# Sums of squares over each head: one product in full fp32, or two single-pass products of rounded squares and their rests

## The chip, the cores and the metric

The kernel runs on one core of a Trainium2 chip. The metric is the device time of one execution in microseconds; less is better. The program is laid out by hand: every engine (TensorE, ScalarE, VectorE, GpSimd, and SyncE for most loads) has its own list of instructions, and semaphores between the lists say who waits for whom.

## The reference, cut to what matters

Two transformer blocks follow each other. The first has two layers over 512 latent tokens and 256 context tokens, each with projections, two attentions, a short convolution, a merge and an expert stage; the second has one layer. The part that the change touches is the normalisation of every head of the queries and keys of the first block, over 64 numbers:

```python
def rmsnorm(x, g):
    x32 = x.astype(jnp.float32)
    y = x32 * lax.rsqrt(jnp.mean(x32 * x32, axis=-1, keepdims=True) + EPS)
    return (y * g.astype(jnp.float32)).astype(x.dtype)

def q_heads(p_q, qg, n_heads, n_kv, rope):
    B, n, _ = p_q.shape
    q = rmsnorm(p_q.reshape(B, n, n_heads, HEAD_DIM), qg)
    if rope is not None:
        q = apply_rope(q, *rope)
    ...
```

`kv_heads` does the same for the keys. Latent tokens are turned by the rope after it; context tokens are not. In layer 1 the context needs its keys and values only, not its queries.

## The kernel before, in words

Activations stand with features on the 128 partitions and tokens along the columns. Every dense product is computed in about fp32 precision from single-pass products (type `F32R`): ScalarE rounds the weights of a piece (`act_high`, line 556, tile `wh`), VectorE subtracts to get the rest (`dve_low`, line 565, tile `wl`), the activations exist as `xh` and `xl` in the same way, and TensorE sums three products per block of 128 inputs (`pe_linear3`, line 592). Weights come from DRAM into six half slots of a ring; `wh` and `wl` have two halves each.

The queries and keys of a layer are ten tiles of 128 features (two heads each): `("r", 0)` and `("r", 1)` are keys, the other eight are queries. A tile has T columns (`rope_T`): 768 in layer 0; in layer 1 768 for the two key tiles and 512 for the queries. A projection is 24 products, each as one instruction of 512 columns or as two of 512 and 256. After it, per tile n:

- ScalarE (`act_rope_in`) copies the result out of PSUM with the gain (line 897) and squares it (line 899). The scratch buffers `work[n % 2]` and `work[2 + n % 2]` hold the two.
- TensorE (`pe_head_sums`, line 889) multiplies the squares with `bones`, a constant 128x128 matrix of two blocks of ones, which puts each head's sum on all its partitions. The operands are fp32, and the program shows each instruction as two in the profile. I call this head sum n.
- ScalarE (`act_rope_norm`) takes Ln (line 904) and Exp (line 906) of it, each with a table load ahead; this gives the factor 1/rms.
- VectorE (`dve_rope`) shuffles halves (line 918), multiplies by the sine (line 920), adds GpSimd's cosine part (lines 911 and 924), and multiplies by the factor (line 927).

The order is fixed by the code. TensorE: projection n, in layer 0 then two modulation products (`pe_mod`, line 665, small products that prepare scales and shifts of later stages), then head sum n-1. After projection 9 come head sum 8 and head sum 9, and then the convolution's projections. ScalarE at tile n: the weights' rounding for tile n+1, then `act_rope_in` of n, then `act_rope_norm` of n-1. VectorE at tile n: the weights' rest for tile n+1, then `dve_rope` of n-1. The unit after tile 9 is the first projection of the convolution, and after that its second. `Seen` leaves out waits that an earlier wait of the same engine covers.

Of the kernel before, what the change touches and what calls it, by code (L numbers as in the profile page):

```python
# [6 lines left out]
F32 = mybir.dt.float32  # L7
BF16 = mybir.dt.bfloat16
F32R = mybir.dt.float32r
U32 = mybir.dt.uint32  # L10
ALU = mybir.AluOpType
ACT = mybir.ActivationFunctionType
# [206 lines left out]
def segs(T):  # L219
    return [(0, 512), (512, T)] if T > 512 else [(0, T)]  # L220
# [22 lines left out]
def build(nc, I, cst, cmask, crope, at, out):  # L243
    ctx = ExitStack()
    with ctx:
        def sb(name, cols, dt=F32):
            return ctx.enter_context(nc.sbuf_tensor(name, [128, cols], dt))
# [9 lines left out]
        R1, R2 = 12288, 18432  # L257
        tmp_at = -(-nc.sbuf_base // 32) * 32
        tmp = sb("tmp", 5632)
        C = sb("consts", cst.shape[1])  # L260
        K = lambda n: C[:, at[n][0]:at[n][0] + at[n][1]]
        MB = sb("maskb", NMASK, BF16)
# [28 lines left out]
        def signals(*names):  # L291
            made = [Signal(sem(n)) for n in names]
            SIG.extend(made)
            return made
# [8 lines left out]
            "d_st", "d_mod", "lo", "d_y", "d_xl", "d_sw", "d_z", "d_s", "d_o", "d_cv", "a_rm", "a_ng", "a_su", "a_rc", "a_tl", "a_ov",  # L303
            "d_wg", "d_xo", "r_dve", "e_hb", "e_ht", "e_st", "d_lz", "d_ff", "d_an", "d_out")
        l_rc, l_na, l_ma, l_an = signals("l_rc", "l_na", "l_ma", "l_an")

        class Mem:
            pass
# [43 lines left out]
        for l in (0, 1):  # L352
# [39 lines left out]
        qol, ocl, brh = (nc.alloc_sbuf_tensor_at(n, [128, c], F32R, offset=arena_at + 4 * o)[:, :].rearrange("p (c t) -> p c t", t=T0)  # L392
                         for n, o, c in (("qol", 6144, 6144), ("ocl", R2, 3072), ("brh", R2 + 3072, 3072)))
        GX = gx[:, :].rearrange("p (g t) -> p g t", g=8)
        YX = [[[y[:, 1024 * j:1024 * j + 1024] for j in (0, 1)] for y in ys] for ys in ((y0, y1), (y2, y3))]
        L_ = [AR(R2 + 768 * i, 768) for i in range(4)]
        affT = aff[:, 0:96].rearrange("p (t e) -> p t e", t=6)
# [160 lines left out]
        def dve_low(e, X, u):  # L558
            if u >= len(X.units):
                return  # L560
            m = MD[int(X.key[1])]
            for q, (s, srcs, many, kind, what, arrived) in split_pieces(X, u):
                e.wait_ge(*hi.at(X.key, q))
                o = 1024 * (q % 2)
                e.tensor_tensor(in_heads(X, u, m.WL[:, o:o + many]), heads_of(X, u, halves.aps[s], many),  # L565
                                in_heads(X, u, m.WH[:, o:o + many].bitcast(F32)), ALU.subtract).then_inc(*lo.up(X.key, q))
# [229 lines left out]
        def dve_start(e):  # L796
            e.memset(rows, 0.0).then_inc(*d_st.up("st", "zero"))
            e.memset(ones[:, :], 1.0).then_inc(*d_st.up("st", "ones"))
            e.memset(eps[:, :], EPS).then_inc(*d_st.up("st", "eps"))
            e.memset(cs[:, :], 0.0).then_inc(*d_st.up("st", "cs0"))  # L800
            e.memset(wr[:, 256:272], 0.0).then_inc(*d_st.up("st", "wr0"))
            e.wait_ge(*p_pt.at("st"))
            e.tensor_copy(PT[:, :], bank.of["pt"][:, 0:256]).then_inc(*d_st.up("st", "PT"))
            e.wait_ge(*c_st.at("st", "sig"))
            e.wait_ge(*d_st.at("st", "cs0"))
            e.tensor_tensor(csv[:, :, 0:2], PT[:, 128:144].rearrange("p (w k) -> p k w", w=2),
                            sm[:, 0:16].rearrange("p (w k) -> p k w", w=2), ALU.mult).then_inc(*d_st.up("st", "cs"))
            for k in range(1, KD, 2):
                e.wait_ge(*p_xt.at("st", k))
                e.tensor_copy(XT[:, k, :], bank.of["xt", k][:, 0:T0]).then_inc(*d_st.up("st", "xt", k))  # L810
            e.wait_ge(s_sk, 16)
            e.tensor_scalar(less[:, :], sink[:, :], -1.0, None, ALU.mult).then_inc(*d_st.up("st", "less"))
            e.wait_ge(s_m, 16)
            e.tensor_copy(MB[:, :], AR(R2, NMASK)).then_inc(*d_st.up("st", "mask"))
            dve_mod(e, 0)
# [64 lines left out]
        def rope_T(l, n):  # L880
            return T0 if n < 2 or l == 0 else NX

        def pe_head_sums(e, stage, n, T):
            ps, when = bank.take((stage, "bo", n), c_ln.at(stage, n))
            for w in when:
                e.wait_ge(*w)
            e.wait_ge(*c_sq.at(stage, n))
            for a, b in segs(T):
                i = e.matmul(ps[:, a:b], K("bones"), work[2 + n % 2][:, a:b], start=True, stop=True)
            i.then_inc(*p_bo.up(stage, n))  # L890

        def act_rope_in(e, stage, n, T, M, gain, done, normed):
            ps = bank.of[stage, "r", n]
            e.wait_ge(*done)
            if n > 1:
                e.wait_ge(*d_o.at(stage, n - 2))
            e.activation(work[n % 2][0:M, 0:T], ps[0:M, 0:T], ACT.Copy, scale=gain).then_inc(*c_ev.up(stage, "y", n))
            if normed:
                e.activation(work[2 + n % 2][0:M, 0:T], ps[0:M, 0:T], ACT.Square).then_inc(*c_sq.up(stage, n))

        def act_rope_norm(e, stage, n, T):
            sq = work[2 + n % 2][:, 0:T]
# [5 lines left out]
        def pool_rope(e, stage, n, M, cos):  # L908
            e.wait_ge(*d_sw.at(stage, n))
            y = work[n % 2][0:M, 0:NX]  # L910
            e.tensor_tensor(y, y, cos[0:M], ALU.mult).then_inc(*l_rc.up(stage, n))

        def dve_rope(e, stage, n, T, M, sin, dst, lo_, normed, swap=SWAP16):
            y, sq, z = work[n % 2], work[2 + n % 2], work[4]
            e.wait_ge(*c_ev.at(stage, "y", n))
            if n:
                e.wait_ge(*d_o.at(stage, n - 1))
            e.stream_shuffle(z[0:M, 0:NX], y[0:M, 0:NX], swap).then_inc(*d_sw.up(stage, n))
            e.wait_ge(*d_sw.at(stage, n))
            e.tensor_tensor(z[0:M, 0:NX], z[0:M, 0:NX], sin[0:M], ALU.mult).then_inc(*d_z.up(stage, n))  # L920
            e.wait_ge(*l_rc.at(stage, n))
            e.wait_ge(*d_z.at(stage, n))
            if normed:
                e.tensor_tensor(y[:, 0:NX], y[:, 0:NX], z[:, 0:NX], ALU.add).then_inc(*d_s.up(stage, n))
                e.wait_ge(*d_s.at(stage, n))
                e.wait_ge(*c_ex.at(stage, n))
                e.tensor_tensor(dst, y[:, 0:T], sq[:, 0:T], ALU.mult).then_inc(*d_o.up(stage, n))
            else:
                e.tensor_tensor(dst, y[lo_:M, 0:NX], z[lo_:M, 0:NX], ALU.add).then_inc(*d_o.up(stage, n))
# [68 lines left out]
        def dve_proj(e, l, norm):  # L998
            X = WX[l]
# [10 lines left out]
            for n in range(10):  # L1010
                dve_low(e, X, X.unit["r", n] + 1)
                mods(n)
                if n:
                    dve_rope(e, X.key, n - 1, rope_T(l, n - 1), 128, K("sin1"), dsts[n - 1], 0, True)
            dve_low(e, X, X.unit[CONV[0]] + 1)
            dve_rope(e, X.key, 9, rope_T(l, 9), 128, K("sin1"), dsts[9], 0, True)
            T = T0 if l == 0 else NX
            for j, name in enumerate(CONV):
# [1637 lines left out]
```

## Time and profile before

| | us |
|---|---|
| median of 3 runs | 3527.2 |
| lowest and highest of them | 3522.58 and 3527.33 |
| the profiled execution | 3522.45 |
| its span, first to last instruction | 3520.6 |
| TensorE products busy in it | 3278.1 |
| ScalarE busy | 1004.9 |
| VectorE busy | 1242.5 |

The profile's busy time of TensorE is that of pipelined products, so a product's duration reaches beyond the start of the next one; the distance from one start to the next tells what it occupies. The chain of waits follows the work that ended last back from its end, at each step to what released it. In a timeline a bracket behind a row tells how long the engine was idle before it and what released it. All times of the rows are from the start of the span.

### The profile page before, as it was taken

To read this page: it belongs to the slowest core of one execution; us is meant where nothing else is said; L and a number is where in the kernel's file an instruction comes from. 1 tells how busy PE (TensorE), PEld (TensorE's weight loads), DVE (VectorE), ACT (ScalarE), POOL (GpSimd) and SP (SyncE) were. 2 spreads that over 40 slices of the span, in tenths; PEclk is the share of its full clock that TensorE was granted. 3 is DMA by queue.
4 is the path that set the end of the run, shared out by engine and by line. 5 is a ranking of instruction groups with operands and counts; after the bars stand their busy time and mean duration, and the time that the engine had idled before them with its cause. 6 is when DMAs were issued, how large, how long until landed. Compare 5 with 4: busy or idle time off the path is not lost.

```text
span 3520.6 us, 48007 instructions
## 1 busy us (share of the span) xinstructions
PE 3278.1 (93%) x21250; PEld 2200.8 (63%) x21250; DVE 1242.5 (35%) x1821; ACT 1004.9 (29%) x1571; POOL 221.8 (6%) x142
## 2 busy tenths in 40 slices
PE   6999999999799999989999996988879999989998
PEld 5787667888334343467768882332328766858887
DVE  3335642233401011145563333111125444353333
ACT  3623541122210001037353222000022354342223
POOL 0100000121000000001000220000002010120000
PEclk9999999999799999999999998999999999989999
DMA  7540014221999999743102329999983121323331
GB/s 216 151 143 25 1 49 122 64 61 59 335 398 399 385 350 395 298 64 81 42 1 72 97 90 369 421 421 421 421 327 87 35 58 37 96 60 97 101 96 66
DMA packets 385614, 617.00 MB, mean 175 GB/s; under 512 B 99234, under 2 KB 288896, under 8 KB 360704
## 3 DMA queue, kind: packets, MB, share of 16 engines
q1 hardware_dynamic: 378064, 596.50, 47.9%
q0 software_dynamic: 4384, 15.73, 1.3%
q8 instruction: 168, 2.75, 0.3%
q10 hardware_dynamic: 2960, 1.71, 0.2%
q14 instruction: 38, 0.31, 0.0%
HBM read 606.54 MB, written 7.34 MB: 174 GB/s over the span
## 4 chain that ended last, share of the span: by engine, by line
PE 81%; DMA 10%; DVE 4%; ACT 3%; issue 1%; POOL 0%; ACTq 0%; SPq 0%; DVEq 0%
PE ps L592 32%; PE ps L1844 6%; PE ps L2228 5%; PE ps L1083 4%; DMA ring<-in_w_e_up 4%; PE ps L1172 3%; PE ps L1880 3%; PE ps L1847 3%; DMA ring<-in_w_e_down 3%; PE ps L1133 3%; PE ps L644 3%; PE ps L1347 3%; PE ps L1839 2%; PE ps L613 2%; PE ps L1885 2%; PE ps L1876 2%
## 5 line engine op out<-in xcount | busy, mean ns | idle before, releaser
L592 PE MATMUL ps<-xh,wh 128*128 128x512 f32 x1912 | 638.2, 372 | 19.4 <-DVE xl L2074 9.3
L592 PE MATMUL ps<-xl,wh 128*128 128x512 f32 x1912 | 630.7, 368 | 0.0
L592 PE MATMUL ps<-xh,wl 128*128 128x512 f32 x1912 | 630.2, 368 | 0.0
L565 DVE TENSOR_TENSOR wl<-ring,wh 128x1024 fp32r<-128x1024 f32 (+1 forms) x259 | 333.1, 1287 | 443.0 <-ACT wh L556 441.4
L592 PEld LDWEIGHTS ps<-xh,wh 128*128 128x128 f32 x1912 | 330.6, 189 | 101.3 <-issue 23.8
L556 ACT ACTIVATE wh<-ring 128x1024 fp32r<-128x1024 f32 (+1 forms) x259 | 271.9, 1050 | 421.1 <-PE ps L592 161.7
L592 PEld LDWEIGHTS ps<-xh,wl 128*128 128x128 f32 x1912 | 330.6, 189 | 61.0
L592 PEld LDWEIGHTS ps<-xl,wh 128*128 128x128 f32 x1912 | 330.2, 189 | 58.7 <-issue 0.5
L1844 PE MATMUL ps<-ring,arena 128*32 128x512 f32 x1344 | 177.6, 600 | 0.9 <-ACT arena L1592 0.9
L1839 PE MATMUL ps<-ring,arena 128*64 128x512 f32 x704 | 163.2, 605 | 12.4 <-DMA ring<-in_w_e_up 8.0
L1094 DVE TENSOR_REDUCE sm<-ps 128x2 f32<-128x1536 f32 (+3 forms) x96 | 142.3, 1482 | 42.0 <-PE ps L1083 41.6
L1083 PE MATMUL ps<-arena 64*128 64x256 f32 (+3 forms) x800 | 150.9, 451 | 2.6 <-DVE arena L1043 1.8
L1112 ACT ACTIVATE tmp<-ps,sm 128x768 f32<-128x768 f32 (+3 forms) x176 | 132.7, 763 | 46.5 <-DVE sm L1097 39.0
L1133 PE MATMUL ps<-consts,tmp 128*128 128x128 f32 x832 | 126.8, 284 | 20.5 <-DVE arena L1189 12.2
L2005 DVE SCALAR_TENSOR_TENSOR y<-ps,aff,y 128x1024 fp32r<-128x1024 f32 x16 | 20.5, 1284 | 306.9 <-ACT y L1936 306.9
L1471 POOL TENSOR_TENSOR arena<-arena,tmp 128x768 f32<-128x768 f32 (+1 forms) x32 | 65.8, 2059 | 980.5 <-DVE tmp L1429 980.5
L1133 PEld LDWEIGHTS ps<-consts,tmp 128*128 128x128 f32 x832 | 88.3, 141 | 59.0 <-issue 21.8
L1839 PEld LDWEIGHTS ps<-ring,arena 128*64 128x64 f32 x704 | 48.4, 138 | 115.5 <-issue 80.4
L1876 PE MATMUL ps<-ring,arena 128*64 128x512 f32 x360 | 93.7, 596 | 21.7 <-DMA ring<-in_w_e_down 13.7
L1172 PE MATMUL ps<-arena 128*64 128x256 f32 (+1 forms) x896 | 99.6, 368 | 14.6 <-DVE arena L1156 14.6
L1156 DVE COPY arena<-ps 128x512 f32<-128x512 f32 (+1 forms) x136 | 87.2, 657 | 69.9 <-PE ps L1133 69.9
L1083 PEld LDWEIGHTS ps<-arena 64*128 64x128 f32 (+1 forms) x800 | 86.8, 187 | 38.0 <-issue 28.4
(277 smaller groups left out, 4437.1 us busy)
## 6 DMA issues: line engine op xcount, KB each, us to landing
ring<-in_w_e_gate SPq DMA_DIRECT2D x87, 1024.0 KB, 19.7
ring<-in_w_e_up SPq DMA_DIRECT2D x85, 1024.0 KB, 20.2
ring<-in_w_e_down SPq DMA_DIRECT2D x85, 1024.0 KB, 20.7
ring<-in_w_in SPq DMA_DIRECT2D x112, 512.0 KB, 3.9
ring<-in_w_ada SPq DMA_DIRECT2D x96, 512.0 KB, 4.9
arena<-in_w_e_up SPq DMA_DIRECT2D x43, 1024.0 KB, 17.7
arena<-in_w_e_down SPq DMA_DIRECT2D x43, 1024.0 KB, 20.1
arena<-in_w_e_gate SPq DMA_DIRECT2D x41, 1024.0 KB, 20.4
```

What stands on the lines that cost most here:

```text
L556: e.activation(in_heads(X, u, m.WH[:, o:o + many]), heads_of(X, u, halves.aps[s], many), ACT.Copy).then_inc(*hi.up(X.key, q))
L565: e.tensor_tensor(in_heads(X, u, m.WL[:, o:o + many]), heads_of(X, u, halves.aps[s], many), in_heads(X, u, m.WH[:, o:o + many].bitcast(F32 ...
L592: i = e.matmul(ps[0:M, a:b], w[:, k, 0:M], h[:, k, a:b], start=k == 0 and p == 0, stop=k == 7 and p == 2)
L1083: x = e.matmul(ps[:, col:col + k.shape[-1]], q, k, start=first, stop=last, skip_group_check=True)
L1094: e.tensor_reduce(mx, A.units(i, A.scores(i)), AX, ALU.max).then_inc(*a_rm.up(A.stage, i))
L1112: e.activation(dst[:, u], src[:, u], ACT.Exp, bias=A.small(i, 1)[:, u:u + 1], scale=s["scale"], accum_out=A.small(i, 2)[:, u:u + 1]).then_ ...
L1133: x = e.transpose(ps[:, 128 * c:128 * c + 128], src[:, u, 128 * b:128 * b + 128], ident)
L1172: e.matmul(ps[r0:r0 + 64, q0:q1], v, pt, start=x == 0, stop=x == len(pv) - 1, skip_group_check=True)
L1839: i = e.matmul(pa[64 * h:64 * h + 64, 512 * w:512 * w + 512], rows_of(1, kk, x, 0, 64), W[:, k, 512 * h:512 * h + 512], start=kk == 0, sto ...
L1844: e.matmul(pa[64 * h + g:64 * h + g + 32, 512 * w:512 * w + 512], rows_of(0, kk, x, g, g + 32), W[:, k, 512 * h:512 * h + 512], start=kk = ...
L1876: i = e.matmul(ps[64 * x:64 * x + 64, 512 * h:512 * h + 512], HT2[p % 2][:, x, k % 4, k // 4, :], w, start=k == 0, stop=k == 7)
L2228: i = e.matmul(ps[:, n:n + 512], ff_part(h, f)[c], w[:, 0, n:n + 512], start=f == 0 and p == 0, stop=f == 31 and p == 2, skip_group_check= ...
```

## The change

The squares are split as the weights are: a rounded part and a rest, both of type `F32R`, and the sum over each head becomes two single-pass products, one of either part, added up in PSUM. `bones` is cast to `F32R` in place once, at the start, by VectorE. ScalarE makes the rounded part by a Copy into a new tile `sqh`; there is one such tile, so the Copy of tile n waits for head sum n-1 (`p_bo`). VectorE makes the rest in the place of the squares (`dve_square_low`, tile `sql`). Head sum n waits for that subtraction (`d_sl`) and no more for the Square (`c_sq`).

```diff
...
+        bones = nc.alloc_sbuf_tensor_at("bonesr", [128, 128], F32R, offset=consts_at + 4 * at["bones"][0])[:, :]
+        sqh = nc.alloc_sbuf_tensor_at("sqh", [128, 768], F32R, offset=tmp_at + 4 * 4352)[:, :]
+        sql = [nc.alloc_sbuf_tensor_at(f"sql{i}", [128, 768], F32R, offset=tmp_at + 4 * 768 * (2 + i))[:, :] for i in (0, 1)]
...
             e.wait_ge(*c_st.at("st", "sig"))
+            e.tensor_copy(bones, K("bones")).then_inc(*d_st.up("st", "bones"))
             e.wait_ge(*d_st.at("st", "cs0"))
...
-            e.wait_ge(*c_sq.at(stage, n))
-            for a, b in segs(T):
-                i = e.matmul(ps[:, a:b], K("bones"), work[2 + n % 2][:, a:b], start=True, stop=True)
+            e.wait_ge(*d_st.at("st", "bones"))
+            e.wait_ge(*d_sl.at(stage, n))
+            for p, part in enumerate((sqh, sql[n % 2])):
+                for a, b in segs(T):
+                    i = e.matmul(ps[:, a:b], bones, part[:, a:b], start=p == 0, stop=p == 1)
             i.then_inc(*p_bo.up(stage, n))
...
                 e.activation(work[2 + n % 2][0:M, 0:T], ps[0:M, 0:T], ACT.Square).then_inc(*c_sq.up(stage, n))
+                if n:
+                    e.wait_ge(*p_bo.at(stage, n - 1))
+                e.wait_ge(*c_sq.at(stage, n))
+                e.activation(sqh[:, 0:T], work[2 + n % 2][:, 0:T], ACT.Copy).then_inc(*c_sh.up(stage, n))
...
+        def dve_square_low(e, stage, n, T):
+            sq = work[2 + n % 2][:, 0:T]
+            e.wait_ge(*c_sh.at(stage, n))
+            e.tensor_tensor(sql[n % 2][:, 0:T], sq, sqh[:, 0:T].bitcast(F32), ALU.subtract).then_inc(*d_sl.up(stage, n))
...
                 if n:
+                    dve_square_low(e, X.key, n - 1, rope_T(l, n - 1))
                     dve_rope(e, X.key, n - 1, rope_T(l, n - 1), 128, K("sin1"), dsts[n - 1], 0, True)
             dve_low(e, X, X.unit[CONV[0]] + 1)
+            dve_square_low(e, X.key, 9, rope_T(l, 9))
             dve_rope(e, X.key, 9, rope_T(l, 9), 128, K("sin1"), dsts[9], 0, True)
```

Three places in the order of the engines follow. On ScalarE in layer 1 a query tile's work stood like this (`d_o` is VectorE's last multiplication, `dn` a projection's end, `p_bo` a head sum, `s_h5` a load):

```order
L897 ACTIVATE tmp<-ps,PT 128x512 [waits d_o,dn]
L899 ACTIVATE tmp<-ps 128x512
L904 ACT_TABLE_LOAD
L904 ACTIVATE tmp<-ps,eps 128x512 [waits p_bo]
L906 ACT_TABLE_LOAD
L906 ACTIVATE tmp<-tmp 128x512 [waits c_ln]
L556 ACTIVATE wh<-ring 128x1024 [waits s_h5]
```

and now:

```order
L905 ACTIVATE tmp<-ps,PT 128x512 [waits d_o,dn]
L907 ACTIVATE tmp<-ps 128x512
L911 ACTIVATE sqh<-tmp 128x512 [waits c_sq,p_bo]
L916 ACT_TABLE_LOAD
L916 ACTIVATE tmp<-ps,eps 128x512
L918 ACT_TABLE_LOAD
L918 ACTIVATE tmp<-tmp 128x512 [waits c_ln]
L561 ACTIVATE wh<-ring 128x1024 [waits s_h5]
```

The Copy has come between the Square and the first table load, and the wait for a head sum has moved from Ln ahead to it; lines after the change are higher by 5 to 17.

On VectorE in layer 1 the stretch from one tile's last multiplication to the next one's stood like this (`hi` is ScalarE's rounding of weights, `c_ex` Exp, `l_rc` GpSimd's part):

```order
L927 TENSOR_TENSOR arena<-tmp 128x512 [waits c_ex,d_s]
L565 TENSOR_TENSOR wl<-ring,wh 128x1024 [waits hi]
L918 STREAM_SHUFFLE tmp<-tmp 128x512 [waits d_o,c_ev]
L920 TENSOR_TENSOR tmp<-tmp,consts 128x512 [waits d_sw]
L924 TENSOR_TENSOR tmp<-tmp 128x512 [waits d_z,l_rc]
L927 TENSOR_TENSOR arena<-tmp 128x512 [waits c_ex,d_s]
```

and now (`c_sh` is the new Copy, `sql_60` the rest):

```order
L944 TENSOR_TENSOR arena<-tmp 128x512 [waits c_ex,d_s]
L570 TENSOR_TENSOR wl<-ring,wh 128x1024 [waits hi]
L928 TENSOR_TENSOR sql_60<-tmp,sqh 128x512 [waits c_sh]
L935 STREAM_SHUFFLE tmp<-tmp 128x512 [waits d_o,c_ev]
L937 TENSOR_TENSOR tmp<-tmp,consts 128x512 [waits d_sw]
L941 TENSOR_TENSOR tmp<-tmp 128x512 [waits d_z,l_rc]
L944 TENSOR_TENSOR arena<-tmp 128x512 [waits c_ex,d_s]
```

The subtraction stands behind the last multiplication and the weights' rest, ahead of the shuffle.

On TensorE at the end of layer 0's tiles head sums 8 and 9 and the convolution's first projection stood like this (`d_mod`, `c_sq` and `c_ln` also tell when a PSUM bank is free; `lo` is the weights' rest):

```order
L889 MATMUL ps<-tmp,consts 128x512 [waits d_mod]
L889 MATMUL ps<-tmp,consts 128x256
L889 MATMUL ps<-tmp,consts 128x512 [waits c_sq,c_ln]
L889 MATMUL ps<-tmp,consts 128x256
L592 MATMUL ps<-xh,wh 128x512 [waits lo]
L592 MATMUL ps<-xh,wh 128x256
```

and now:

```order
L897 MATMUL ps<-sqh,bonesr 128x512 [waits d_sl,d_mod]
L897 MATMUL ps<-sqh,bonesr 128x256
L897 MATMUL ps<-sql_60,bonesr 128x512
L897 MATMUL ps<-sql_60,bonesr 128x256
L897 MATMUL ps<-sqh,bonesr 128x512 [waits d_sl,c_ln]
L897 MATMUL ps<-sqh,bonesr 128x256
L897 MATMUL ps<-sql_61,bonesr 128x512
L897 MATMUL ps<-sql_61,bonesr 128x256
L597 MATMUL ps<-xh,wh 128x512 [waits lo,c_sq]
L597 MATMUL ps<-xh,wh 128x256
```

Each head sum has as many instructions for the rounded part as for the rest, and both head sums wait for VectorE (`d_sl`).

## Rows read from the trace of the kernel before

**Rows 1.** Page: engines' share of the span, and the chain's shares

```profile
PE 3278.1 (93%) x21250; PEld 2200.8 (63%) x21250; DVE 1242.5 (35%) x1821; ACT 1004.9 (29%) x1571; POOL 221.8 (6%) x142
...
PE 81%; DMA 10%; DVE 4%; ACT 3%; issue 1%; POOL 0%; ACTq 0%; SPq 0%; DVEq 0%
```

**Rows 2.** Chain of waits, layer 0's tiles: start us, us, engine, tile, line

```profile
97.04 1.49 PE ps L889 x4
...
106.85 1.00 PE ps L665 x16
...
183.98 2.78 PE ps L889 x8
186.76 8.32 PE ps L592 x48
```

**Rows 3.** Chain of waits, layer 1's tiles from tile 4 on

```profile
1613.60 5.76 PE ps L592 x24
...
1619.38 0.69 ACT tmp L897
...
1620.58 1.28 ACT L904
...
1624.51 0.96 ACT wh L556
1625.48 1.24 DVE wl L565
...
1626.76 5.75 PE ps L592 x24
...
1640.27 1.12 PE ps L889 x2
```

**Rows 4.** Timeline of ScalarE, both layers: start us, us, instruction

```profile
183.81 0.80 ACT L899 ACTIVATE tmp<-ps 128x768 f32<-128x768 f32 x1
184.64 1.28 ACT L904 ACT_TABLE_LOAD   x1
...
188.90 1.04 ACT L556 ACTIVATE wh<-ring 128x1024 fp32r<-128x1024 f32 x1
...
1587.10 1.28 ACT L904 ACT_TABLE_LOAD   x1
```

**Rows 5.** Timeline of VectorE: layer 0's last tiles, one of layer 1

```profile
189.09 0.96 DVE L927 TENSOR_TENSOR arena<-tmp 128x768 f32<-128x768 f32 x1 [5.87 <-ACT tmp L906]
189.97 1.22 DVE L565 TENSOR_TENSOR wl<-ring,wh 128x1024 fp32r<-128x1024 f32 x1
...
191.12 0.73 DVE L918 STREAM_SHUFFLE tmp<-tmp 128x512 f32<-128x512 f32 x1
...
1622.58 0.69 DVE L924 TENSOR_TENSOR tmp<-tmp 128x512 f32<-128x512 f32 x1 [1.18 <-POOL tmp L911]
```

**Rows 6.** Timeline of TensorE, layer 1: head sum 0, two products of a projection

```profile
1585.28 1.45 PE L889 MATMUL ps<-tmp,consts 128*128 128x512 f32 x4
...
1613.94 0.39 PE L592 MATMUL ps<-xl,wh 128*128 128x512 f32 x1
1614.17 0.40 PE L592 MATMUL ps<-xh,wl 128*128 128x512 f32 x1
```

**Rows 7.** Timeline of TensorE: work after two gaps

```profile
58.84 0.55 PE L613 MATMUL ps<-wh,xh 128*128 128x256 f32 x1 [7.07 <-DVE xl L865]
...
62.37 0.27 PE L613 MATMUL ps<-wh,xl 128*128 128x256 f32 x1
...
1548.62 0.55 PE L613 MATMUL ps<-wh,xh 128*128 128x256 f32 x1 [6.54 <-DVE xl L865]
```

**Rows 8.** Slices: us, busy of each engine, then clock (third from last), DMA, GB/s

```profile
1552.00:1553.00 1.00, 1.00 (x6) 1.00 (x6) 0.96 (x3) 0.65 (x2) 0.00 (x0) 0.50 0.00 0
1553.00:1554.00 1.00, 1.00 (x7) 1.00 (x6) 1.00 (x2) 0.22 (x1) 0.00 (x0) 0.52 0.00 0
...
2446.00:2448.00 2.00, 1.17 (x6) 0.17 (x2) 0.00 (x0) 0.00 (x0) 0.00 (x0) 1.00 1.01 418
```

More of the change, by code:

```diff
@@ L259, in build @@
         tmp = sb("tmp", 5632)
+        consts_at = -(-nc.sbuf_base // 32) * 32
         C = sb("consts", cst.shape[1])
@@ L305, in build @@
         l_rc, l_na, l_ma, l_an = signals("l_rc", "l_na", "l_ma", "l_an")
+        c_sh, d_sl = signals("c_sh", "d_sl")
         class Mem:
```

## The prediction

> **What bounds the kernel now.** The page comes first: the engines' shares of the span and the shares of the chain that ended last [rows 1]. TensorE is busy for 93% of the span and stands for 81% of that chain, so a microsecond of TensorE is as a rule a microsecond of the kernel. The change touches two short places only, the projections of the ten query and key tiles in layer 0 (about 77 to 186 us) and in layer 1 (about 1568 to 1641 us), so the chain of waits of each is read next. In layer 0 [rows 2] it is TensorE alone: per tile a projection of 8.32, a modulation product of 1.00 and a head sum, 10.81 in all (97.04 to 107.85). In layer 1 [rows 3] it is not. From tile 2 on a projection has 512 columns, and the chain leaves TensorE after one (1619.36), runs through ScalarE (evacuation, Square, then Ln and Exp of the tile before, each behind a table load, then the rounding L556 of the weights two tiles ahead) and VectorE (L565, the weights' rest), and comes back for the projection two tiles later at 1626.76: 13.16 for two tiles, 6.58 each. There TensorE waits little, but it is already the other engines that set the pace. This is what the reader should keep: in layer 0 the new work on ScalarE and VectorE has cover, in layer 1 it has none.
>
> **What the change removes.** In layer 0 two head sums take 2.78 (183.98), so 1.39 each; the 24 products of a projection over the same 768 columns take 8.32, so 0.347 each [rows 2]. Two single-pass products are then 0.69, and I add 0.1 for the change of operands: 0.8, a gain of 0.59. With 512 columns a single pass is 0.23 (1613.94 to 1614.17) [rows 6]; two with the tail of 0.39 are 0.62 against 1.12 of the head sum at 1640.27 [rows 3], less 0.1 again: a gain of 0.4.
>
> **What it adds.** Per tile one Copy on ScalarE (the rounded squares) and one subtraction on VectorE (their rest). No row shows this Copy. The Square of 768 columns takes 0.80 [rows 4], the rounding Copy of 1024 columns 0.96 in the chain [rows 3]; I take 0.85 for 768, and 0.62 for 512 with its wait on the Square. The subtraction has the form of rows 5: 0.96 for 768 columns, 0.69 for 512. The one cast of the block matrix at the start is 128 columns wide and lies beside the loading of the inputs: nothing.
>
> What matters is what stands ahead of them. The Copy of tile n waits for head sum n-1, since there is one buffer for rounded squares, and Ln and Exp of tile n-1 and L556 for tile n+2 are queued behind it on ScalarE. The subtraction of tile n stands on VectorE behind the last multiplication of tile n-1 (which waits for Exp n-1) and behind L565 for tile n+2 (which waits for that L556). Head sum n waits for the subtraction, and the projection of tile n+2 stands behind head sum n on TensorE. So there is a closed round that was not there before: head sum n-1, Copy n, Ln and Exp n-1, L556, L565, subtraction n, head sum n.
>
> Its length with 768 columns: a head sum and its way to ScalarE 0.9; Copy 0.85; table load to L556 4.26 (184.64 to 188.90) [rows 4]; L556 to L565 1.07; L565 to the next operation 1.15 (189.97 to 191.12); subtraction 0.96 [rows 5]; 0.05 to TensorE: 9.24. With 512 columns: 0.72; Copy 0.62; table load to L565 4.90 (1620.58 to 1625.48) [rows 3]; 1.15; subtraction 0.69 [rows 5]; 0.05: 8.13.
>
> **Layer 0.** The round of 9.24 is shorter than TensorE's new period of about 10.2, so tiles 0 to 7 gain: 8 x 0.59 = 4.7. Tile 9 is another matter: head sum 9 follows head sum 8 with no projection between. Before, its Square was done (184.61) while TensorE was at head sum 8. Now, with head sum 8 seen at 184.9: Copy until 185.75, L556 at 190.0, L565 at 191.1, the subtraction from 192.2 to 193.2, head sum 9 until 194.05, where the first convolution projection could start at about 186.7. That is +7.35, and the layer +2.65.
>
> **Layer 1.** No modulation product fills the time, and a projection is 5.6. Head sum 0 stays at 1585.28 [rows 6]. Square 1 ends at 1587.09 (the table load of 1587.10 [rows 4] follows it); Copy until 1587.95, L556 at 1592.2, L565 at 1593.3, the subtraction until 1595.4: head sum 1 at 1595.5. One round later (its Ln and Exp still 768 wide, the rest 512) head sum 2 at 1604.3, and then seven rounds of 8.13: head sum 9 at 1661.2, where it stood at 1640.27 [rows 3]. That is 20.9 later, less the gain of 0.4 in it: +20.5. After it TensorE has projection upon projection, as in layer 0 from 186.76 on [rows 2], with nothing that waits for a fixed time: the loss isn't made up, nor is layer 0's.
>
> **The clock.** In front of both head sums 9 TensorE now idles for 7 to 8 us. After a gap of 6.54 the work from 1548.62 on [rows 7] ran with a granted clock of 0.50, the 1.2 GHz level, and in the slice from 1553 still at 0.52 [rows 8]: some 5 us at half rate, a loss of 2.5. After a gap of 7.07 products take 0.55 at 58.84 and 0.27 from 62.37 on [rows 7]: 3.5 us, a loss of 1.7. I take 2.1 for each of the two: +4.2. A slice of the expert stage with TensorE busy for 1.17 of 2.00 kept 1.00 (2446 to 2448) [rows 8], so I take nothing for the gaps of 2 us, nor for the one of 3.8 at head sum 1; were they to count, up to 8 more.
>
> **The sum.** -4.7 + 7.35 + 20.5 + 4.2 = +27.35. The profiled execution took 3522.45 (span 3520.6 and 1.85 around it), which gives 3549.8; the median of the runs shown, 3527.2, is 4.75 above it, and gives 3554.6. I take 3555.
>
> **Rivals.**
> - *TensorE bounds all of it, and the waits are hidden.* Then 12 sums of 768 columns gain 0.59 and 8 of 512 gain 0.4: -10.3, 3517. For it: the 93%. Against: the chain of rows 3, where ScalarE and VectorE fill 7.4 of 13.16 (1619.36 to 1626.76), and the place of the subtraction in VectorE's order: it takes a round under the 6.1 that TensorE needs for a tile, and mine is 8.13. 3%.
> - *Layer 0's gain and a shorter round cancel.* It needs the round of layer 1 at about 6.6, without both additions on it, and only the two end waits: +2.65 + 7 - 3.6 + 4.2 = +10, 3537; within 0.2% only if the clock also stays up. 7% for the whole case, 4 of these within 0.2%.
> - *The one buffer doesn't bind.* Then not the round but the old path of two tiles sets the pace: 13.16 plus Copy 0.62, subtraction 0.69 and the head sum behind it 0.5, or 7.5 for a tile, 0.6 less than 8.13 over 8 tiles: 5 less, 3550. 8%.
> - *The clock falls at the short gaps too.* A projection at half rate takes 11 instead of 5.6, so each fall costs 2 to 3 until the gap is used up: three or four of them, 3563. The Trainium skill, TensorE: Matmul & The Clock Gate, HAM oscillation — how this bites in real kernels, tells of loops whose bursts of products alternate with waits and that start every burst at half clock. By that rule this rival would be the forecast; the slice of 2446 at 1.00 [rows 8] doesn't bear it out for gaps this short. 10%.
>
> **How the numbers follow.** The forecast has 72%. The low end takes layer 1 with a round shorter by a tenth and no loss of clock on the profiled execution's base: 3522.45 + 2.65 + 16 = 3541. The high end takes the fourth rival and its spread: 3565. About 12 in 100 lie outside. 0.2% is 7 us, about what a measurement of this kernel can tell from no change. Faster 0.03, same 0.05, slower 0.92.
>
> **What would show it.** In layer 0 tiles come 10.2 apart, and the head sums take 0.7 to 0.8; head sum 9 waits some 8 us for the subtraction, and L592 behind it starts at the half clock level. In layer 1 tiles come 8.1 apart instead of 6.6, with some 2 us of TensorE idle ahead of each head sum, released by the subtraction on VectorE. Wrong would be: head sums of layer 1 that are released by TensorE's own order; a table load more per tile; a Copy well over 1 us; or a stage after 1700 us that ends earlier relative to its start.

## The result, and the profile after

The changed kernel takes 3559.51 us (median of 4 runs, 3554.78 to 3562.07), the kernel before beside it 3526.93: a ratio of 1.0092, with a 95% interval of 1.0079 to 1.0104, so 33 us slower. The forecast was 3555, in a range of 3541 to 3565. The profiled execution took 3560.6, its span is 3558.8, that is 38.2 more than the span of before.

The page of the changed kernel has the same engine shares as [rows 1], but for ScalarE and VectorE, which have some 15 us more to do each. Nothing in it names the place of the loss:

```profile
PE 3279.3 (92%) x21246; PEld 2205.2 (62%) x21250; DVE 1257.2 (35%) x1842; ACT 1019.9 (29%) x1591; POOL 221.5 (6%) x142
...
PE 80%; DMA 10%; DVE 4%; ACT 4%; issue 1%; ACTq 0%; POOL 0%; SPq 0%; DVEq 0%
```

The place is in the chain of waits (start us, us, engine, tile, line). In layer 0, against [rows 2]:

```profile
98.60 0.90 PE ps L897 x4
99.50 8.48 PE ps L597 x48
...
108.98 0.89 PE ps L897 x4
...
182.40 0.91 PE ps L897 x4
...
183.33 0.84 ACT sqh L911
...
188.64 0.96 DVE arena L944
...
190.66 0.96 DVE sql L928
191.62 0.14 issue
191.76 1.62 PE ps L897 x4
193.38 8.97 PE ps L597 x48
```

A tile now takes 10.38 (98.60 to 108.98) against 10.81. At the end the chain leaves TensorE: between head sum 8 (182.40) and head sum 9 (191.76) stand Copy 9, two table loads with Ln and Exp, the last multiplication L944, the weights' rest and the subtraction. In layer 1, against [rows 3], it leaves TensorE in every tile:

```profile
1606.91 7.57 PE ps L597 x24
...
1623.30 0.71 PE ps L897 x2
1624.04 0.63 ACT sqh L911
...
1628.62 0.96 ACT wh L561
...
1630.74 0.69 DVE sql L928
...
1631.57 1.11 PE ps L897 x2
...
1640.25 0.71 PE ps L897 x2
...
1673.73 1.19 PE ps L897 x2
1674.93 15.12 PE ps L597 x57
```

Head sum 3 to head sum 4 is 8.27 and 4 to 5 is 8.68; head sums 2 to 9 (1614.90 to 1673.73) come 8.40 apart on average, where a tile took 6.58. The last one ends at 1674.93, before it was 1641.39. The list of what TensorE waited for in layer 1 (1585 to 1680 us; in total, times, longest) has one line; before, all its waits there came to 0.6 us:

```profile
PE ps L897 <- DVE sql L928: 22.2, 9, 7.6
```

The slices show what the gaps do to the clock (us, busy time of TensorE, its weight loads, VectorE, ScalarE and GpSimd; then the granted clock, DMA share, GB/s):

```profile
192.00:194.00 2.00, 2.00 (x7) 1.71 (x8) 0.94 (x2) 0.58 (x1) 1.67 (x1) 0.50 0.89 248
...
1632.00:1634.00 2.00, 2.00 (x6) 1.57 (x5) 0.79 (x3) 1.28 (x2) 1.79 (x1) 0.50 0.85 249
...
1650.00:1652.00 2.00, 2.00 (x6) 1.54 (x6) 0.69 (x1) 1.97 (x3) 0.89 (x1) 0.50 0.46 139
```

0.50 is the 1.2 GHz level. It came after the long gap at layer 0's end, and also in layer 1 after gaps of 2.09 us, at head sums 4 and 6 and for the last part of head sum 8. Head sum 3, behind a gap of 2.25, kept the full clock.

Behind the last head sum of a layer the half clock lasts into the next projection. In layer 0 that takes 8.97 (193.38) for 8.32 in [rows 2]. In layer 1 its products start at 1674.73, and those of the projection after it at 1682.40: 7.67, where the kernel before has 5.48 (1641.46 to 1646.94):

```profile
1674.73 0.63 PE L597 MATMUL ps<-xh,wh 128*128 128x512 f32 x1
...
1682.40 0.39 PE L597 MATMUL ps<-xh,wh 128*128 128x512 f32 x1
```

For the experiments the profiled execution of each kernel is cut into stretches, by the chain: the tiles of a layer from the first product of projection 0 to the first product of the first convolution projection, and what lies before, between and behind. The tiles' columns repeat within 0.1 us between kernels that do the same there, but for the changed layer 1 (96.77 and 96.37). The other columns hold the rest of the kernel, where mostly the same code runs; "between" and "behind" range over 4.7 and 5.6 us from one kernel's profiled execution to another's. Each ratio is to the kernel before as it ran beside that kernel; its medians there were 3525.1 to 3526.9.

| kernel | start | tiles, layer 0 | between | tiles, layer 1 | behind | median, ratio [95%] |
|---|---|---|---|---|---|---|
| before | 77.88 | 108.88 | 1381.72 | 72.91 | 1879.21 | 3526.9 |
| changed | 79.45 | 113.93 | 1384.77 | 96.77 | 1883.88 | 3559.5, 1.0092 [1.0079, 1.0104] |
| layer 0 only | 78.90 | 113.92 | 1384.96 | 72.93 | 1878.89 | 3531.9, 1.0016 [1.0007, 1.0025] |
| layer 1 only | 78.64 | 108.88 | 1381.52 | 96.37 | 1879.99 | 3550.2, 1.0070 [1.0056, 1.0084] |
| subtraction early | 79.33 | 106.45 | 1384.87 | 81.04 | 1881.41 | 3534.5, 1.0023 [1.0014, 1.0032] |
| subtraction first | 80.71 | 112.43 | 1383.39 | 85.44 | 1880.03 | 3543.8, 1.0051 [1.0037, 1.0065] |
| two buffers | 78.32 | 113.93 | 1384.93 | 94.38 | 1882.94 | 3556.3, 1.0084 [1.0070, 1.0097] |
| gaps filled | 80.27 | 113.03 | 1381.95 | 94.16 | 1878.29 | 3549.6, 1.0068 [1.0054, 1.0082] |
| layer 0, gap filled | 80.03 | 113.19 | 1381.98 | 72.92 | 1879.18 | 3530.0, 1.0012 [1.0003, 1.0021] |
| layer 0, nine sums | 79.05 | 105.26 | 1386.21 | 72.96 | 1880.42 | 3522.2, 0.9992 [0.9982, 1.0001] |
| new order | 79.31 | 104.92 | 1385.20 | 82.02 | 1881.65 | 3533.0, 1.0022 [1.0012, 1.0031] |
| new order, fp32 | 79.27 | 108.86 | 1383.38 | 77.79 | 1881.40 | 3532.3, 1.0017 [1.0008, 1.0026] |

So of the 38.2 us of the profiled execution 28.9 lie in the two layers' tiles: 5.05 and 23.86. With the one projection behind each layer's tiles it is 31.5 (5.7 and 25.8), against 32.6 by the medians. The same sum comes near the measured loss in the other kernels too:

| us more than before | tiles and the projection behind them | by the ratio |
|---|---|---|
| changed | 31.5 | 32.4 |
| layer 0 only | 5.9 | 5.6 |
| layer 1 only | 24.1 | 24.7 |
| subtraction early | 7.2 | 8.1 |
| subtraction first | 18.4 | 18.0 |
| two buffers | 28.8 | 29.6 |
| gaps filled | 25.2 | 24.0 |
| layer 0, gap filled | 4.3 | 4.2 |
| layer 0, nine sums | -3.6 | -2.8 |
| new order | 6.5 | 7.8 |
| new order, fp32 | 6.3 | 6.0 |

The two columns differ by 1.4 at most, which is less than the intervals leave open.

### The profile page after: what moved, and what is told of

Read it like the earlier page. It is cut to its first block, busy times and chain, and to the rows that moved or that the text cites. A ratio compares the mean times of both kernels' runs of the same rounds, so it can differ in the third digit from the quotient of the medians.

```text
span 3558.8 us, 48081 instructions
## 1 busy us (share of the span) xinstructions
PE 3279.3 (92%) x21246; PEld 2205.2 (62%) x21250; DVE 1257.2 (35%) x1842; ACT 1019.9 (29%) x1591; POOL 221.5 (6%) x142
## 4 chain that ended last, share of the span: by engine, by line
PE 80%; DMA 10%; DVE 4%; ACT 4%; issue 1%; ACTq 0%; POOL 0%; SPq 0%; DVEq 0%
PE ps L597 31%; PE ps L1863 6%; PE ps L2247 5%; PE ps L1102 4%; DMA ring<-in_w_e_up 4%; PE ps L1191 3%; PE ps L1899 3%; PE ps L1866 3%; PE ps L649 3%; DMA ring<-in_w_e_down 3%; PE ps L1152 3%; PE ps L1366 3%; PE ps L1858 2%; PE ps L618 2%; PE ps L1904 2%; PE ps L1895 2%
## 5 line engine op out<-in xcount | busy, mean ns | idle before, releaser
L597 PE MATMUL ps<-xh,wh 128*128 128x512 f32 x1912 | 635.6, 370 | 24.7 <-DVE xl L2093 14.9
L1102 PEld LDWEIGHTS ps<-arena 64*128 64x128 f32 (+1 forms) x800 | 87.3, 188 | 38.4 <-issue 28.8
```

Of the source, the lines that this page charges most:

```text
L597: i = e.matmul(ps[0:M, a:b], w[:, k, 0:M], h[:, k, a:b], start=k == 0 and p == 0, stop=k == 7 and p == 2)
L1102: x = e.matmul(ps[:, col:col + k.shape[-1]], q, k, start=first, stop=last, skip_group_check=True)
```

## The experiments

The theory: the loss is made in the tiles, by the wait ahead of head sum 9 and by the round of layer 1, in which head sum n waits for a subtraction that is queued behind the Ln and Exp of head sum n-1. Against it stood a loss that is spread over the kernel, the one buffer of rounded squares, and the clock.

**One layer at a time.** In the layer that keeps the old product, the Copy and the subtraction fall away too.

```diff
-            e.wait_ge(*d_sl.at(stage, n))
-            for p, part in enumerate((sqh, sql[n % 2])):
+            if stage == "x0":      # "x1" in the second kernel
+                e.wait_ge(*d_sl.at(stage, n))
+                for p, part in enumerate((sqh, sql[n % 2])):
...
+            else:
+                e.wait_ge(*c_sq.at(stage, n))
+                for a, b in segs(T):
+                    i = e.matmul(ps[:, a:b], bones.bitcast(F32), work[2 + n % 2][:, a:b], start=True, stop=True)
```

> Only layer 0's head sums are changed; layer 1 keeps the fp32 product. Theory (the loss is made at fixed places: the wait at the end of each layer's tiles, and the round in layer 1): the round is covered in layer 0, so that the ten products' gains stay, and the wait of some 8 us ahead of the last head sum outweighs them: 3527 + 5 = 3532 us (3529 to 3536), layer 1's last head sum as early after its first one as in the kernel before. Rival A (the loss is spread over the kernel: the clock, later transfers, the waits between stages): 3537 or more. Rival B (the shorter products pay in layer 0 as a whole): 3525 or less.

> Only layer 1's head sums are changed; layer 0 keeps the fp32 product. Theory: layer 1's nine rounds of 8.4 us against 6.58 us per tile in the kernel before, the first two of 768 columns and the last wait make +24: 3527 + 24 = 3551 us (3548 to 3555); with the run of layer 0 alone it adds up to the whole, +29 to +33. Rival A (loss spread over the kernel): about half of the whole, 3543. Rival C (the clock, which falls after the gaps, is what costs, and not the round): the half clock's columns in layer 1 would be worth 10 us or more.

Layer 0 alone costs 0.16%, or 5.6 us of 3525; layer 1 alone 0.70%, or 24.7. Both are what the theory gave, and together they make 30 of the 33. In the tiles each layer costs the same alone as with the other, within 0.4 (113.92 and 113.93; 96.37 and 96.77), and a layer that keeps the old product costs nothing. Rivals A and B fall.

**The subtraction ahead of the last multiplication.** VectorE issues subtraction n as soon as Copy n is done, and then waits for Exp n-1.

```diff
             if normed:
                 e.tensor_tensor(y[:, 0:NX], y[:, 0:NX], z[:, 0:NX], ALU.add).then_inc(*d_s.up(stage, n))
+                if ahead:
+                    ahead()          # dve_square_low of the next tile
                 e.wait_ge(*d_s.at(stage, n))
                 e.wait_ge(*c_ex.at(stage, n))
```

> Both layers as changed, but VectorE issues the subtraction of tile n ahead of the last multiplication of tile n-1, which waits for the Exp, and no longer behind it and behind the weights' rest; tile 9's too. Theory (what costs is the round, in which head sum n waits for a subtraction that is queued behind the Ln and Exp of head sum n-1): the round is cut open, layer 1's tiles follow at 6.6 to 7.0 us in place of 8.4, the wait ahead of head sum 9 falls from 8 to 2 us: 3559 - 31 = 3528 us (3523 to 3535). Rival A (the loss is spread): 3550 or more. Rival D (the one buffer of rounded squares holds the round, whatever the order on VectorE): tiles in layer 1 at 8 us, 3550.

3534.5: some 25 of the 33 us go with the place of one instruction on VectorE, so its place was the cause, and the one buffer (rival D) does not hold the tiles by itself. Layer 0's tiles take 106.45, faster than before, since head sum 9 waits 2.0 us only. But layer 1 stays 8.1 us longer than before, near the upper end of what was expected. Its chain shows another loop:

```profile
1612.49 5.75 PE ps L597 x24
...
1619.53 0.63 ACT sqh L911
...
1625.09 1.24 DVE wl L570
...
1626.46 5.74 PE ps L597 x24
...
1647.75 1.78 POOL tmp L923
...
1650.24 0.61 DVE sql L928
...
1650.99 0.70 PE ps L897 x2
```

From one projection to that of two tiles later it is 13.97, where [rows 3] had 13.16: the old path of two tiles, now with the Copy on it. The round is gone, the Copy's 0.63 and its hand-overs are not. Most of the rest is one wait of 4.4 us at head sum 9 (1650.99): its subtraction stands in this order behind the shuffle of tile 8, GpSimd's part and the addition. The theory had put the wait ahead of head sum 9 at 2 us.

**The subtraction ahead of the weights' rest only.** It still stands behind the last multiplication.

```diff
             for n in range(10):
-                dve_low(e, X, X.unit["r", n] + 1)
-                mods(n)
                 if n:
                     dve_square_low(e, X.key, n - 1, rope_T(l, n - 1))
+                dve_low(e, X, X.unit["r", n] + 1)
+                mods(n)
+                if n:
                     dve_rope(e, X.key, n - 1, rope_T(l, n - 1), 128, K("sin1"), dsts[n - 1], 0, True)
```

(and the same for tile 9.)

> Both layers as changed, but VectorE issues the subtraction ahead of the weights' rest (1.23 us), still behind the last multiplication of the tile before. Theory (the round): the weights' rest and the hand-overs around it leave the round, some 1.1 us at each end and in each tile, but a second loop, over two tiles, comes in: projection n, y and the square, Copy, Ln and Exp, the weights' rounding, the subtraction, the weights' rest, projection n+2, 15.2 us for two tiles: 7.6 per tile in layer 1 against 8.4, and the waits ahead of both head sums 9 at 7.3 and 6.5: 3559.5 - 6.5 - 2 = 3551 us (3548 to 3554). Rival (the weights' rest is hidden in the round by ScalarE's work): 3557 or more.

3543.8, 16 us better than the changed kernel by the medians and 14.5 by the ratios, where 8.5 were expected: the estimate missed. The weights' rest was on the round (the rival falls), and the loop over two tiles that was forecast is there, but it is 14.28 (1619.09 to 1633.37) and not 15.2:

```profile
1619.09 5.74 PE ps L597 x24
...
1626.11 0.63 ACT sqh L911
...
1630.80 0.69 DVE arena L944
1631.49 0.23 DVE sql L928
...
1632.01 1.23 DVE wl L570
1633.37 5.74 PE ps L597 x24
```

The subtraction runs while ScalarE rounds the weights, so that 0.23 of it is on the path; the estimate had put both one after the other. The waits ahead of the two head sums 9 came as forecast, 7.3 and 6.4.

**Two buffers for the rounded squares** in layer 1 (from tile 3 on, 512 columns each).

```diff
-                if n:
+                if stage == "x1" and n > 2:
+                    e.wait_ge(*p_bo.at(stage, n - 2))
+                elif n:
                     e.wait_ge(*p_bo.at(stage, n - 1))
                 e.wait_ge(*c_sq.at(stage, n))
-                e.activation(sqh[:, 0:T], ...
+                e.activation(rounded(stage, n)[:, 0:T], ...
```

> Both layers as changed, but in layer 1 from tile 3 on the rounded squares have two buffers of 512 columns: Copy n waits for head sum n-2 only. Theory (the order on VectorE and ScalarE makes the round): Copy n leaves the round, 0.63 us in seven tiles, but Ln, Exp, the weights' rounding, their rest and the subtraction still follow one another behind head sum n-1: 7.7 us per tile, 3559 - 4.5 = 3554 us (3550 to 3556). Rival D (the one buffer binds): the tiles follow at 6.6 to 7.0 us, 3559 - 11 = 3548 or less, and no head sum but the last waits over 1 us for its subtraction.

3556.3, just outside of the 3550 to 3556 that were expected, and by the intervals not certainly faster than the changed kernel. The tiles of layer 1 gain 2.4 us, half of what was worked out. The head sums wait less often (7 times) but longer. The chain tells why:

```profile
1622.33 0.70 PE ps L900 x2
1623.03 5.50 PE ps L600 x24
...
1629.76 0.63 ACT sqhb L916
...
1636.46 0.70 DVE sql L933
...
1637.30 0.88 PE ps L900 x2
1638.18 6.90 PE ps L600 x24
```

The path now goes from a head sum through the projection behind it to the head sum two tiles later, 14.97 here (1622.33 to 1637.30). Half of that is 7.5 per tile, the number of the third rival ahead of the result. It doesn't last: the next one is 16.54 (1637.30 to 1653.84), since the projection on the path runs at the half clock for part of its time (6.90, and 7.08 after it, for 5.50). In the changed kernel a projection was beside the round, and its half clock was hidden but for 0.1 ahead of head sum 3; here it isn't.

**The gaps filled with products**, which write the head sum's own bank and are overwritten by it.

```diff
             e.wait_ge(*d_st.at("st", "bones"))
+            for _ in range(30 if n == 9 else 14 if n == 1 and stage == "x1" else 6 if n and stage == "x1" else 0):
+                e.matmul(ps[:, 0:512], bones, MD[int(stage[1])].XH[:, 0, 0:512], start=True, stop=True)
             e.wait_ge(*d_sl.at(stage, n))
```

> Both layers as changed, with single-pass products of 512 columns put ahead of the waits for the subtraction (30 ahead of both head sums 9, 14 ahead of layer 1's head sum 1, 6 ahead of its head sums 2 to 8); they write the head sum's own bank, which the head sum then starts afresh, so they only keep TensorE at work in the gaps. Theory (the round makes the loss, the clock is a small part): layer 1's head sums stay 8.3 us apart, the clock no longer falls after the gaps, which gives back 1.2 us at layer 0's end and 2.5 to 3 us in layer 1: 3559 - 4 = 3555 us (3553 to 3557). Rival C (the half clock makes the loss): 3549 or less. If the products get in the way of head sums, 3559 or more.

3549.6 was outside of what the theory gave, and close to rival C's 3549. The slices show that the clock stayed up:

```profile
1632.00:1634.00 2.00, 2.00 (x10) 1.63 (x10) 0.75 (x2) 1.99 (x4) 0.00 (x0) 1.00 0.00 0
1650.00:1652.00 2.00, 1.66 (x8) 0.99 (x6) 1.81 (x3) 1.47 (x3) 0.00 (x0) 1.00 0.01 4
```

and the chain that the round is what it was, now 8.22 from head sum to head sum:

```profile
1619.40 0.75 PE ps L899 x2
...
1627.62 0.75 PE ps L899 x2
```

Inside the tiles the filling gives back 0.9 us in layer 0 and 2.6 in layer 1, near what the theory had; a sooner start of an occupied TensorE, 0.04 for 0.14, is part of it. What the theory left out are the projections directly behind the two head sums 9: 8.34 for 8.97, and 5.49 for 7.67. Together that is 6.3, against 10 by the medians and 8.5 by the ratios, whose intervals just touch. So the clock stands for a fifth to a quarter of the loss, and rival C falls: with it at 1.00 the kernel still loses 24. In the profiled executions the stretches between the layers and behind them are shorter by 2.8 and 5.6, which is more than these projections. So the next run was one where the tiles of one layer only are in question.

**Layer 0 alone, with its gap filled.** The edit is the 30 products ahead of head sum 9, in the kernel that changes layer 0 only.

> Only layer 0's head sums are changed (as in the run of layer 0 alone, 3531.9 us), with 30 single-pass products of 512 columns in head sum 9's own bank ahead of its wait, which keep TensorE at work there. Theory C1 (the half clock costs only where it is seen at layer 0's end: 0.7 in head sum 9, 0.9 in the projection behind it): 3531.9 - 1.5 = 3530.4 us. Theory C2 (a fall of the clock there also lets it fall again behind it, at the first products of the attention and in the choice of the experts, where the run of layer 0 alone lost 1.4 and some 1.5 us more against the kernel before): 3531.9 - 4.5 = 3527.4 us, and the attention's start no later, against layer 0's end, than in the kernel before. If the wait itself is all of the loss, 3531 or more.

3530.0 is C1's number; the two ratios, 1.0012 and 1.0016, overlap, so by the runs' times alone even the 1.9 us are not certain. In the tiles the filled gap gives back 0.7 (113.92 to 113.19) and in the projection behind them 0.85 (9.19 to 8.34), together near C1's 1.5. But the trace has what C2 speaks of: the stretch between the layers is 3.0 us shorter, 1381.98 as in the kernel before. Another part of it is at the attention's first products, where the two kernels do the same work. The slice of layer 0 alone, unfilled:

```profile
310.00:312.00 2.00, 1.82 (x11) 1.18 (x9) 0.75 (x2) 1.85 (x4) 0.00 (x0) 0.59 0.00 0
```

and with the gap filled, some 120 us earlier:

```profile
310.00:312.00 2.00, 1.75 (x12) 1.37 (x12) 1.38 (x2) 2.00 (x5) 0.00 (x0) 1.00 0.00 0
```

The clock fell in the one and not in the other, after like waits. It goes the other way too: in layer 1's attention the changed kernel has 1.49 for six products (1750.64) where the kernel with all gaps filled has 2.27 (1743.44). Nor does C2 explain the kernels with the subtraction early and with nine sums in layer 0, which have no long gap there and yet need 1384.9 and 1386.2 between the layers. Whether a stretch far behind an edit keeps its clock changes with the edit; that a filled gap makes it better as a rule is not shown.

**The gain by itself: head sums 0 to 8 of layer 0 only.** Head sum 9, which has no cover, and layer 1 keep the fp32 product; the condition of the first experiment becomes `stage == "x0" and n < 9`.

> The change in layer 0's head sums 0 to 8 alone; head sum 9 of layer 0 and all of layer 1 keep the fp32 product, so that no head sum waits at layer 0's end. Theory: the gain of a shorter product is real where the round is covered: nine times the 0.44 us by which the tile's period is shorter in the changed kernel, 3525 - 4 = 3521 us (3519 to 3523), and no wait for the subtraction of over 1 us on TensorE. Rival F (the gain of a tile is given back at layer 0's end or behind it, by ScalarE's last Ln and Exp or by the weights): 3524 or more.

The tiles of layer 0 take 105.26, so 3.62 us less, where nine times 0.44 were expected: the gain exists where the round is covered. The one line of what TensorE waited for there:

```profile
PE ps L898 <- DVE sql L937: 0.3, 1, 0.3
```

The time is 3522.2, a ratio of 0.9992 with 1 within its interval: as expected in size, and too small to be told from nothing. It is the only version of the change that did not lose.

**A new order for both layers,** with the rounding of the squares on VectorE, head sums 9 in fp32, and the weights of tile n+2 rounded ahead of Ln and Exp; and the same order with every head sum in fp32.

```diff
 # ScalarE, per tile
-                act_high(e, X, X.unit["r", n] + 1)
                 act_rope_in(...)
+                act_high(e, X, X.unit["r", n] + 2)
                 if n:
                     act_rope_norm(e, X.key, n - 1, rope_T(l, n - 1))
 # VectorE, per tile
+            e.tensor_copy(sqh[:, 0:T], sq).then_inc(*c_sh.up(stage, n))
             e.tensor_tensor(sql[n % 2][:, 0:T], sq, sqh[:, 0:T].bitcast(F32), ALU.subtract)...
             e.stream_shuffle(...)
+            dve_low(e, X, X.unit["r", n] + 2)
```

> Head sums 0 to 8 of both layers as two single-pass products, head sums 9 in fp32; the rounding of the squares on VectorE (not ScalarE), right ahead of the subtraction, both at the head of the tile's work on VectorE; the weights of tile n+2 rounded on ScalarE ahead of tile n-1's Ln and Exp. So the subtraction waits for no Ln or Exp. Theory: TensorE bounds both layers again, at 10.37 us per tile in layer 0 and 5.65 + 0.70 = 6.35 in layer 1 against 10.81 and 6.58: 3525 - 4 - 2 = 3519 us (3516 to 3522). Rival E (VectorE, with 5.4 us of work in a tile of layer 1 and a wait for GpSimd within it, becomes the bound): over 6.5 us per tile in layer 1, 3522 or more.

> The order of the run before, but every head sum as one product in full fp32, with no rounding and no subtraction: what the order alone is worth. Theory: TensorE bounds the kernel before in both layers, so the order alone gives nothing: 3525 us (3523 to 3527). Rival G (the kernel before is held in layer 1 by ScalarE and the weights of the tile after next): 3523 or less.

Both miss. Layer 0 does what it should (104.92), but layer 1's tiles take 82.0, and 77.8 with fp32 products: the order alone costs 4.9 us there. ScalarE's timeline with fp32 products (a bracket: idle before it, and what released it) shows the wait that had been overlooked:

```profile
1625.13 0.69 ACT L907 ACTIVATE tmp<-ps,PT 128x512 f32<-128x512 f32 x1 [0.89 <-DVE arena L950]
...
1626.19 1.06 ACT L561 ACTIVATE wh<-ring 128x1024 fp32r<-128x1024 f32 x1
...
1632.09 0.69 ACT L907 ACTIVATE tmp<-ps,PT 128x512 f32<-128x512 f32 x1 [0.89 <-DVE arena L950]
```

The evacuation of a tile needs one of two y buffers, which the last multiplication, L950, sets free; that waits for Exp. So evacuation, Square, Ln, Exp, last multiplication is a loop over each single tile. In the kernel before the weights' rounding runs beside the last multiplication; ahead of Ln it is on the loop, which becomes 6.96 (1625.13 to 1632.09), where a tile took 6.58. Neither theory had named this loop. With the split squares it is longer still, and the chain takes it through VectorE in place of Exp (the sine's multiplication L943, 1.70 here, is 0.68 at 1621.47 with fp32 products; why is not settled):

```profile
1610.29 0.69 ACT tmp L907
...
1614.47 1.70 DVE tmp L943
...
1617.78 0.69 ACT tmp L907
```

That is 7.49 from evacuation to evacuation, so rival E, over 6.5 in layer 1, is borne out.

## Why the prediction held, and where it did not

**The round was right, and it is the cause.** That the subtraction's place behind Exp n-1 and the weights' rest closes a round was the main step; moving it ahead of both took layer 1's tiles from 96.8 to 81.0. Its size was put at 8.13 and is 8.40 on average. Where the clock stays up it is 8.27 (1623.30 to 1631.57), so 0.14 of the difference is in the pieces of the sum, most of it the hand-over to an idle TensorE, 0.14 where 0.05 was taken. The other 0.13 is the half clock, by which head sum 4 takes 1.11 instead of 0.71. Over seven rounds that is 1.9. Head sums 1 and 2 were put at 1595.5 and 1604.3, 10.2 and 19.0 behind head sum 0; they came 10.3 and 20.0 behind it, as head sum 1 took 1.62 at the half clock and 0.99 with the gaps filled.

**The gain of a head sum in layer 0 failed in size.** It was put at 0.59, and a tile's period fell by 0.44 (10.81 to 10.37 on average over tiles 2 to 7). Head sums take 0.89 where 0.8 was worked out, and the projection behind one takes 8.48 where it had been 8.32, which the step did not have at all. Over eight tiles, with a wait of 0.3 at head sum 7 where a modulation result on VectorE (L699) stands ahead of the subtraction, that is 1.5 less than forecast.

**The end wait of layer 0 was right:** head sum 9 was expected some 8 us late and waited 8.47 for the subtraction, through the steps that were listed. With the projection behind it the layer came to +5.7, against +2.65 and 2.1 for the clock; with the gap filled it is +4.3. So the gain was 1.5 too high and the clock some 0.8 too high, and the two errors offset each other in part, which is luck.

**The clock: right in sum at the ends, wrong at the short gaps.** The sum had 2.1 for each end and nothing for gaps of 2 to 4 us. Head sum 9 and the projection behind it, against the kernel with the gaps filled, lost 1.3 in layer 0 (191.76 to 202.35, and 192.34 to 201.64) and 2.6 in layer 1 (1673.73 to 1682.40, and 1668.69 to 1674.74): 3.9 in place of 4.2. That the short gaps cost nothing is the step that failed: after head sum 1's gap of 3.96 and after two gaps of 2.09 the clock was at 0.50, and with the numbers above that is 0.6 at head sum 1 and 0.9 in the seven rounds. The slice of the expert stage in [rows 8], which kept 1.00, was no guide. The Trainium skill, TensorE: Matmul & The Clock Gate, HAM oscillation — how this bites in real kernels, tells of a loop in which every burst of products behind a wait starts at the slow clock. This trace agrees in part: the clock was at 0.50 from 1632 and from 1650 us, but at 1.00 behind the gap of 2.25 ahead of head sum 3. The fourth rival had its condition right and its price wrong, 8 us more where some 1.5 were lost: the round was longer than projection and head sum, so a slowed projection (7.57 at 1606.91) ended just before the subtraction did and cost 0.1, and what cost otherwise were the slowed head sums. The time alone, 3559.5, would not tell it from the forecast: it lies between 3555 and the rival's 3563.

**The miss of 4.5 us.** Up to the projection behind each layer's tiles the changed kernel loses 31.5, where the sum has 27.35. The 4.1 between them are 0.9 in layer 0, and 3.2 in layer 1 (rounds, head sums 1 and 2, and 0.5 of the clock at its end). The medians differ by 32.6, so about 1 us lies elsewhere, and no run resolves that; 0.7 of the 5.2 by which 32.6 exceeds the sum went to the base and to rounding. By the profiled executions the part elsewhere looks larger, 38.2 against 31.5, since that of the kernel before (3522.45) was as fast as the fastest of its runs. The 3 us between the layers come back in all three kernels with the same layer 0 (1384.8 to 1385.0) and go with the gap filled, but kernels that end layer 0 without a long gap have them too (1384.9 with the subtraction early, 1386.2 with nine sums); what is left of them beyond the projection stays open.

**The rivals.** TensorE bounding all (3517) is refuted by 22.2 us of waits on it in layer 1, and a round of 6.6 (3537) by the measured 8.40. The one buffer: the loop that the third rival described is real, 14.97 for two tiles once the buffer is doubled, but with one buffer the round is longer and binds.

## What to carry to other kernels

An instruction that is added to an in-order queue takes over every wait that stands ahead of it: ask of each operand that TensorE needs next what the engine that makes it is told to wait for first. Follow loops over one tile and over two tiles, through the buffers as well as through the queues: when the longest one was cut here (8.4 per tile), another stood at 7.0 to 7.9 each time, and an order that was meant to cut one lengthened a loop through the y buffers. A shorter product pays only where other work covers the steps that make its operands, here for nine of twenty, and their gain of 3.6 us in the tiles is too small to be told from nothing in a time of 3525.

## What the runs showed that was not expected

- Products behind a single-pass head sum are spaced differently: 24 passes of 768 columns take 8.48, where behind an fp32 head sum they take 8.32. The kernel before has 8.67 behind a modulation product, and the same spacing came in every kernel here. Why is not settled.
- An idle TensorE starts later once its operand is there: 0.14 from the subtraction's end to head sum 9, and 0.04 where products had filled most of the gap (192.22 to 192.26 in the layer 0 kernel).
- In layer 1 of the changed kernel the granted clock was at 0.50 right behind two of three gaps of 2.09 us, and at 1.00 behind gaps of 0.44 to 0.92 and behind one of 2.25. A slowed projection beside a longer round cost next to nothing, while the slowed head sums on the round cost 0.1 to 0.4 each.
- Six like products of the attention, 120 us behind the edit, took 2.43 or 1.49, as the clock had fallen or not: an edit moves such places by 1 us each, both ways, in code that it doesn't touch.
